# Closing part of the feed-forward: three of four residual additions on GpSimd

### What does this kernel compute?

```python
def rms_norm(x, g):
    xf = x.astype(F32)
    y = xf * lax.rsqrt(jnp.mean(xf * xf, axis=-1, keepdims=True) + RMS_EPS)
    return y.astype(x.dtype) * g
...
def moe_ffn(h, p):
    ...
    y = jnp.zeros((T + 1, D), yb.dtype).at[slot_tok].add(yb * slot_g[:, None])[:T]
    return y.reshape(B, L, D)
...
def first_block(...):
        ...
        hf = modulate(rms_norm(x, g_pre_ffn[l]), mx[3], mx[4])
        x = x + mx[5] * rms_norm(moe_ffn(hf, p), g_post_ffn[l])
...
def second_block(...):
        ...
        h = rms_norm_2(x, norm_w[l]) * (1.0 + scale[:, None, :]) + shift[:, None, :]
        proj = h @ w_in[l]
```

### What does the change do?

The additions of the first three tiles move from VectorE to GpSimd, behind its wait for all of the gathers. The last tile's addition stays on VectorE and has a semaphore of its own, `last_added`.

```diff
@@ gpsimd
             for m in range(NT_X):
                 pool.wait_ge(arrived[m], 16 * TOP_K)
+            for m in range(NT_X - 1):
+                pool.wait_ge(s["scaled"], m + 1)
+                nc.gpsimd.tensor_tensor(x[:, m, :], x[:, m, :], y[:, m, :], ALU.add).then_inc(s["added"], 1)
@@ scalar
                 if m:
-                    root_of(1, x[:, m - 1, :], "added", m, m - 1)
+                    root_of(1, x[:, m - 1, :], *(("added", m) if m < NT_X else ("last_added", 1)), m - 1)
                     norm(m - 1)
@@ vector, add(m)
-                dve.wait_ge(s["scaled"], m + 1)
-                nc.vector.tensor_tensor(x[:, m, :], x[:, m, :], y[:, m, :], ALU.add).then_inc(s["added"], 1)
+                if m == NT_X - 1:
+                    dve.wait_ge(s["scaled"], m + 1)
+                    nc.vector.tensor_tensor(x[:, m, :], x[:, m, :], y[:, m, :], ALU.add).then_inc(s["last_added"], 1)
```

More of the change, by code:

```diff
@@ L1660, in finish_ffn @@
         s, block = held.enter_context(stage(nc, "ffn_end", "summed", "loaded", "turned", "kept", "biases", "diag", "rows",
-                                            "row", "gain", "squared_y", "root_y", "inverse_y", "scaled", "added",
+                                            "row", "gain", "squared_y", "root_y", "inverse_y", "scaled", "added", "last_added",
                                             "squared_x", "root_x", "inverse_x", "normed", "x_turned", "out_act",
```

### Where does the old version spend its time?

How to read it: one execution, slowest core, us unless ns; L and a number is a source line. 1 busy time by engine, 2 the same in 40 slices (tenths; PEclk the granted TensorE clock), 3 DMA queues, 4 the chain that set the end, 5 groups by cost and what they waited for, 6 DMA issues and landing times. The chain is left out here.

```text
span 2775.2 us, 59698 instructions
## 1 busy us (share of the span) xinstructions
PE 2476.9 (89%) x22364; PEld 1213.3 (44%) x22364; DVE 1227.3 (44%) x2185; ACT 683.7 (25%) x1488; POOL 477.3 (17%) x417
## 2 busy tenths in 40 slices
PE   7998888797899967999999989999997799789998
PEld 4566656565644432333333323333332444455444
DVE  2455655635574263444444444544455312642022
ACT  3334343332600131111111111211112321354000
POOL 0040404042700001111111111111112001354000
PEclk9999999897999978999999999999998799889999
DMA  7000000103083256999999996899896211010221
GB/s 293 23 8 25 7 25 8 63 3 124 14 334 138 76 210 244 418 423 425 423 422 424 423 425 270 365 424 424 361 391 255 102 70 48 16 62 9 76 76 61
DMA packets 116898, 554.02 MB, mean 200 GB/s; under 512 B 13681, under 2 KB 19313, under 8 KB 65298
## 3 DMA queue, kind: packets, MB, share of 16 engines
q1 hardware_dynamic: 99906, 514.00, 45.8%
q0 software_dynamic: 6912, 20.98, 2.0%
q10 hardware_dynamic: 9936, 16.96, 1.7%
HBM read 736.84 MB, written 16.52 MB: 271 GB/s over the span
## 5 line engine op out<-in xcount | busy, mean ns | idle before, releaser
L1504 PE MATMUL moe_gu_ps<-expert_w,xgT 128*32 128x512 f32 x6016 | 683.2, 601 | 63.0 <-PEq L1437 62.9
L1504 PEld LDWEIGHTS moe_gu_ps<-expert_w,xgT 128*32 128x32 f32 x6016 | 232.0, 111 | 496.9 <-issue 496.9
L1524 PE MATMUL moe_down_ps<-expert_w,actT 128*32 128x512 f32 x3008 | 346.3, 593 | 13.8 <-PEq L1437 13.8
L1425 ACT ACTIVATE xgT<-xt,ffn_shift,ffn_gain 128x64 f32<-128x64 f32 x384 | 137.6, 429 | 787.8 <-ACTq L1437 787.8
L1611 DVE COPY expert_w<-b_w 128x2048 f32 x188 | 231.8, 1233 | 172.6 <-DVEq L1437 160.4
L1524 PEld LDWEIGHTS moe_down_ps<-expert_w,actT 128*32 128x32 f32 x3008 | 114.5, 110 | 227.6 <-issue 226.8
L1618 DVE TENSOR_TENSOR biased<-moe_gu_ps,b_gu 128x1024 f32<-128x1024 f32 x47 | 57.6, 1225 | 254.4 <-DVEq L1437 254.4
L1416 POOL DMA_INDIRECT xg<-normed_rows,tokens x96 | 151.6, 1580 | 81.6 <-POOLq L1437 67.0
L1486 POOL COPY tokens<-token_of 128x2 uint32 x47 | 8.6, 182 | 815.7 <-POOLq L1437 815.7
L529 PE MATMUL b2p_ps<-b_w,b_hT 128*128 128x512 f32 (+1 forms) x320 | 121.7, 543 | 3.0 <-PEq L66 3.0
L529 PE MATMUL b2g_ps<-b_w,b_hT 128*128 128x512 f32 x256 | 111.7, 600 | 0.7 <-PEq L57 0.7
(11 more groups left out here) (606 smaller groups left out, 3584.7 us busy)
## 6 DMA issues: line engine op xcount, KB each, us to landing
expert_w<-in_w_experts SPq DMA_DIRECT2D x384, 1024.0 KB, 10.3
b_w<-in_w_experts SPq DMA_DIRECT2D x192, 1024.0 KB
late_w<-in_w_late SPq DMA_DIRECT2D x12, 2048.0 KB, 8.6
b_w<-in_w_in SPq DMA_DIRECT2D x10, 2048.0 KB, 7.5
slot_rows<-yb ACTq DMA_DIRECT2D x94, 128.0 KB
begin_w<-in_w_ada SPq DMA_DIRECT2D x4, 2048.0 KB, 15.1
mix_w<-in_w_in_tok SPq DMA_DIRECT2D x4, 2048.0 KB, 11.7
x<-in_w_rkv SPq DMA_DIRECT2D x4, 1536.0 KB, 6.5
```

Source lines behind the costliest of these rows:

```text
L1425: made = nc.scalar.activation(xgT[:, k, :, :], xt[:, :, k, :], ACT.Identity, scale=gain[:, k:k + 1], bias=shift[:, k:k + 1])
L1504: made = nc.tensor.matmul(ps_gu[UNIT * j:UNIT * j + UNIT, u, :], xgT[:, k, u, :], w[:, k, 512 * j:512 * j + 512], start=(k == 0), stop=(k ...
L1524: made = nc.tensor.matmul(ps_dn[to:to + UNIT, :], actT[:, u, c, :], w[:, i, at:at + 512], start=(c == 0), stop=(c == KD - 1), skip_group_c ...
```

### How long did it take before?

| | |
|---|---|
| median of three runs | 2779.57 us (2769.86 to 2780.97) |
| the profiled execution's own time | 2777.04 us |
| its span in the trace | 2775.2 us |
| TensorE busy | 2476.9 us (89% of the span) |
| VectorE busy | 1227.3 us (44%) |
| ScalarE busy | 683.7 us (25%) |
| GpSimd busy | 477.3 us (17%) |
| the stage's first gather issued | 2122.37 us from the span's start |
| first projection of the second block | 2175.68 us |

### What did the forecast say?

A chain between VectorE and ScalarE was taken to bind the stage. Delays of 3.3 us, about 0.7 us and a little more made some 4.4 us; 2779.57 + 4.4 gave 2784 us, range 2775 to 2791 us.

### What happened to the run time?

The kernel needs nearly the same time, 0.27% more.

The changed kernel takes 2785.46 us (median of 8 runs, 2779.96 to 2791.76), the kernel before 2775.89 us in 8 runs beside it. The ratio is 1.0027, with a 95% interval from 1.0014 to 1.0040: slower by 4 to 11 us, 7.5 us in the middle. The two medians by themselves lie 9.6 us apart.

What follows compares the result with a forecast made beforehand.

Steps and rivals of the forecast that it cites:

- The time freed on VectorE is worth up to 3.7 us if nothing waits.: VectorE in the stage: three additions of 1.23 us taken away save up to 3.7 us if nothing waited for them.
- The first addition waits for the gathers and starts near 2147.: GpSimd's first addition stands behind the wait for all gathers, so it starts near 2147 instead of 2144.17.
- The addition takes an estimated 2.45 us.: One moved addition of 1024 elements on GpSimd, estimated at 2.45 us from 1274 ns for 512 elements.
- The first turn: VectorE waits some 4 us for the first tile's inverse; the rest of the sum begins 3.3 us later.
- The second turn loses another 0.7 us.: Next turn, gathers no longer mattering: waiting, with one addition less to do, loses about 0.7 us more.
- The 1.5 us: VectorE's wait in the second turn: 2.6 us of products against 2.45 us of addition plus 1.6 us of root.
- The third tile's root ends a little later.: End of the stage: the third tile's root and norm end a little later still; no separate size given.
- The rival: GpSimd's additions stretch to 2.9 us beside VectorE, with a slow draw 2794 us; slower by over 0.5%: 4%.
- the sum, 4.4 us: The last write of `b_hT` at 2172.75, and with it the kernel's end, moves later by some 4.4 us.

### Why was the prediction right?

The main cause: GpSimd's first addition stands behind its wait for all 16 gathers, and VectorE stands still for 5.10 us in the middle of the third tile's sum until the root of that first result is there. With the three additions put ahead of the wait, and nothing else changed, the stage took 53.56 us instead of 57.45, against 52.53 before the change: 3.89 of the 4.92 us that the change costs there. The 1.03 us left are the slower additions and what runs beside them. With the first tile's addition alone on GpSimd the stage took 56.61 us, with only the second and third there 53.40 us.

Point by point:

- "The time freed on VectorE is worth up to 3.7 us if nothing waits." Three additions of 1.23 us are gone, but the time was not free. In the first two turns VectorE waits for the root of the moved addition's result. In the third the 1.48 us are a wait for the root of the last tile's sum, a time in which the kernel before did the third addition. VectorE gained three waits, 5.10, 0.46 and 1.48 us, and two of its instructions grew by 1.00 and 0.55 us beside GpSimd's additions: 8.6 us, less 3.7 us of additions, is the 4.9 us by which the stage grew.
- "The first addition waits for the gathers and starts near 2147." The mechanism was right. The size was off: the prediction took the end of the traffic as some 25 us into the stage (2146.7) and the start 0.3 us behind it. In the changed kernel the traffic ended near 2149.9, 25.6 us into the stage, and GpSimd began at 2150.70, some 0.8 us after it; with the first tile's addition alone on GpSimd these 0.8 us came again (traffic until near 2148.8, start at 2149.64). The Trainium skill, in "DMA: Bandwidth & Descriptors", section "Anatomy of one DMA — SWDGE (gpsimd) path", puts a fixed cost of some 2 us on such a DMA, most of it the confirmation behind the last byte. The 0.8 us measured here are less than that, and what they are made of no run shows.
- "The addition takes an estimated 2.45 us." It took 2.34 us, with VectorE busy or idle. The first turn came to 4.1 us where 3.3 were forecast, because the start was 1.1 us later in the stage than forecast.
- "The second turn loses another 0.7 us." It lost 0.2, and 0.2 is also what the prediction's own numbers give: 2.45 us of addition and 1.6 us of root less 2.6 us of products leave 1.45 us, and less the 1.23 us of the addition that VectorE no longer does, 0.2. The 0.7 was a slip in the sum. The 1.5 us came in another form than forecast, 0.46 us of waiting and 1.00 us by which VectorE's second product grew beside GpSimd's addition (2.28 instead of 1.28 us), which cost nothing more, since VectorE would have waited then.
- "The third tile's root ends a little later." It cost 0.6 us where the forecast left 0.4 (4.4 less 3.3 and 0.7), and most of it for a reason that was not forecast: VectorE's scaling of the last tile ran beside GpSimd's third addition and took 1.83 us instead of 1.28 (1.28 again where that addition was back on VectorE), and the inverse of the third tile stands behind it on VectorE. ScalarE waited for that inverse.
- The rival, that GpSimd's additions stretch to 2.9 us beside VectorE, did not come: they took 2.34 us in each run. It was VectorE that was stretched. The 2794 us given for this rival also don't come out of its numbers: before's slowest run, 2780.97, with 4.4 us and three times 0.45 us for the longer additions makes some 2787 us.

The chain was forecast rightly, but that the sum, 4.4 us, met the 4.9 us of the stage so closely is in part luck: the misses, +0.8, -0.5 and +0.2 us, have both signs. So is the nearness of 2784 to the measured 2785.46 us: the forecast started from 2779.57 us, 3.7 us above the median of eight runs. The whole kernel became 7.5 us slower (ratio 1.0027, 1.0014 to 1.0040). The rest of some 2.6 us, or 4.7 by the medians alone, is not explained, and it is not clear that it is there: the interval begins at 4 us, and in the six profiled executions the stage began anywhere from 2118.28 to 2129.55 us, and from its end to the end of the span it took 599.7 to 604.6 us, both in no order of the kernels. With the new semaphore alone the ratio was 1.0000 (0.9991 to 1.0010), so that does not make it. The three other kernels with additions on GpSimd also lie 1.5 to 2.5 us above what their stages explain, each within its interval; a small cost outside of the stage that comes with these additions is left open. By the whole times alone the changed kernel and the one with the additions ahead of the wait (1.0009, 0.9999 to 1.0019) are not quite apart, their intervals overlap a little; it is the stage in the traces that separates them.

The 0.55 us come with GpSimd's third addition: they are there in the three kernels that have it on GpSimd and not where it is back on VectorE. That the reason is the two engines reading SBUF together was not tried by itself; it rests on the traces, told in the last section.

### What carries over to other kernels?

Before work is moved to an engine that has time, read what stands ahead of it in that engine's list: a wait that cost nothing, because nothing came behind it, becomes the start time of the work put there. Ask also who waits for the result, and whether the work filled a wait where it stood. Here the second addition ran beside two products of VectorE and its move still cost 0.2 us, because VectorE then waited for its root; the third had filled a wait of VectorE for ScalarE, so taking it away freed no time.

### What did the runs show of the hardware that was not expected?

VectorE was held up by a GpSimd addition where both of its own inputs lay in SBUF, and not where one lay in PSUM. Of two products of the same sum and shape, the one with an input in PSUM took 1.27 or 1.28 us beside an addition on GpSimd; it had begun 0.16 to 0.26 us before the addition, so that neither was held up shows in GpSimd's 2.34 us, the time that it also takes beside an idle VectorE. The next, with both tensors in SBUF, took 2.28 us in the second turn of the changed kernel and in two turns with the additions ahead of the wait, and 2.37 us with the first addition back on VectorE. Its end came 1.08 or 1.09 us after GpSimd's each time (2159.86 + 2.28 against 2158.71 + 2.34 in the changed kernel; 2144.23 + 2.28 against 2143.09 + 2.34 in the other), while it takes 1.28 us alone: it got little done until GpSimd was through. GpSimd itself took 2.34 or 2.35 us, beside an idle VectorE as beside a busy one.

The Trainium skill says this in "SBUF — State Buffer", section "Who interferes with whom": a VectorE instruction with two SBUF inputs contends with a GpSimd instruction that reads SBUF. By the same page's section "Summary: rules for kernel authors" the second one to issue is blocked until the first has finished. The traces agree, but for some 0.2 us: the product ended 1.08 or 1.09 us after GpSimd and not the full 1.28. An addition on GpSimd that started while a VectorE instruction with two SBUF inputs was running did not occur in this stage.
